# Five instruction orders and the buffer turns of an encoder layer, written anew

### Which function is being tuned?

```python
u = rmsnorm(x, norm_mix)
xl, gl, xp, gp, ml, mp = jnp.split(u @ w_in, SPLITS, axis=-1)      # w_in is 1024 x 5632
xc, new_conv = causal_conv(xl, conv_s, conv_w, conv_b)              # width 4
r = sigmoid(blockdiag(xc, w_rg_a) + b_a); i = sigmoid(blockdiag(xc, w_rg_i) + b_i)
a = exp(-8 * r * softplus(-lam)); h_t = a_t * h_(t-1) + sqrt(1 - a_t**2) * i_t * xc_t
pooled = trailing means over 2/4/8/16 frames of xp, minus xp       # 4 groups of 128 channels
pg = per-group map 128 -> 256 of pooled, * pool_scale
merged = sigmoid(ml) * h * silu(gl) + sigmoid(mp) * pg * silu(gp)
x = x + merged @ w_out
x = x + sigmoid(rmsnorm(x, norm_ple) @ w_ple_gate) * (p @ w_ple)
y = rmsnorm(x, final_norm)
```

### What does the change do?

All five lists keep their steps; their order changes, by 1 to 4 places in the mean and at most 28 (GpSimd's list; 10 on TensorE's). TensorE's list is the same for its first 19 steps, ScalarE's and GpSimd's for 14, VectorE's for 26, SP's for 9. All the buffers' turns are written anew with them. The amounts of work, the functions that emit the steps, and `ZEROS` and `PACED` (waits set by hand) are as before. The diff, cut:

```diff
@@ -30,466 +30,506 @@
 STEPS = {
     "pe": """
...
-        P.1.42 PG.14 P.1.15 CO.1.0 CO.1.1 CO.0.0 CO.0.1 CO.2.0 CO.2.1 FK.1.0 FK.1.1 P.1.43 PG.15 P.2.16 P.2.17 P.2.0
...
+        P.1.7 P.1.24 P.1.25 P.0.26 PG.5 P.0.27 P.0.42 PG.6 GI.14 GR.14 P.0.34 GR.15 GI.15 P.0.43 P.0.35 PG.12
+        PG.7 P.1.40 PG.13 P.1.41 P.1.34 P.1.27 P.1.35 PG.14 P.1.14 P.1.26 P.1.15 P.1.42 CO.2.0 CO.1.0 CO.1.1
+        CO.0.0 CO.0.1 CO.2.1 FK.1.0 P.1.43 PG.15 P.2.16 P.2.17 FK.0.0 P.2.0 CO.3.0 P.2.1 FK.0.1 FK.1.1 CE.1.0
+        CE.1.1 CE.0.0 CO.3.1 CE.0.1 P.2.8 CE.2.0 FK.2.0 FK.2.1 CE.2.1 P.2.9 P.2.2 GR.16 GI.16 P.2.3 GI.17 GR.17
...
     "act": """
...
-        SGP.15 TM.15 SQ.11 SG.14 WGS.2 TMP.14 WGS.0 SG.15 WGS.1 U2.1 SQ2.1 WGS.3 U2.0 SQ2.0 WGS.4 WGS.5 TMP.15 XPC.8
-        U2.2 XPC.9 XC.16 WGS.6 XI.16 WGS.7 XC.17 XI.17 XB.16 TC.1.0 XB.17 SQ2.2 TC.1.1 TC.0.0 TC.0.1 SQ3.1 SG.16 TC.2.0
...
+        SG.14 TMP.14 WGS.2 WGS.1 WGS.0 SG.15 TM.15 U2.1 SQ2.1 WGS.3 SQ2.0 WGS.4 WGS.5 U2.0 TMP.15 U2.2 XPC.9
+        XI.16 XPC.8 WGS.6 WGS.7 XC.16 XC.17 XI.17 XB.16 TC.1.0 TC.1.1 SQ2.2 TC.0.0 TC.0.1 SQ3.1 TC.2.0 SG.16
...
     "dve": """
...
-        MU.14 TMX.14 MA.7 MU.15 TMXP.14 MG.14 SC.14.0 XA.1.0 TMX.15 XA.1.1 U.11.0 XA.0.0 HM.14 XA.0.1 MA.14 SC.15.0
...
+        MA.6 HM.7 MU.14 TMX.14 MA.7 MU.15 TMXP.14 MG.14 XA.1.0 SC.14.0 XA.1.1 U.11.0 TMX.15 XA.0.0 XA.0.1
...
     "pool": """
-        LW.0.0 IOTA ONES NEG IDA IDS RA.0.0 RA.0.1 LW.0.1 RA.1.0 RA.1.1 RA.2.0 RA.2.1 RA.3.0 LW.0.2 RA.3.1 RA.4.0 RA.4.1
-        LW.0.3 RA.5.0 RA.5.1 LW.0.4 PH.0 PH.1 RA.6.0 PLZ.0 RA.6.1 PST.1 H.0 LW.0.5 LRG.0 LRG.1 RA.7.0 HT.0 RA.7.1 PH.4
-        H.1 HT.1 LW.0.6 LW.0.7 LW.0.8 PH.5 PH.2 H.2 HT.2 LW.0.9 PST.5 H.3 HT.3 H.8 HT.8 LW.0.10 H.9 HT.9 PH.3 H.10 HT.10
...
+        LW.0.0 IOTA ONES NEG IDA IDS RA.0.0 RA.0.1 LW.0.1 RA.1.0 RA.1.1 RA.2.0 RA.2.1 RA.3.0 LRG.1 RA.4.0 LW.0.2
+        RA.4.1 RA.3.1 LRG.0 LW.0.3 LW.0.4 RA.5.0 PH.1 PH.0 RA.5.1 PH.5 LW.0.6 RA.6.0 PH.2 PST.1 RA.6.1 RA.7.0
+        H.0 LW.0.7 LW.0.8 HT.0 H.1 PLZ.0 H.2 RA.7.1 HT.1 H.8 H.3 LW.0.5 HT.2 PH.4 HT.3 H.9 LW.0.9 HT.8 LW.0.10
+        H.11 HT.9 H.10 PH.3 LW.0.12 PST.5 LW.0.11 HT.10 H.4 HT.11 HS.0 LP.0 LP.1 PST.2 PH.6 LW.0.13 HS.1 LW.0.14
...
     "sp": """
...
-        LG3 LWG.0 LWG.1 TURN.9 TURN.8 TURN.10 LWG.2 LWG.3 LWG.4 LWG.5 TURN.11 TURN2.1 LC.2 TURN2.0 LWG.6 LWG.7 LW.1.4
...
+        WB.0.17 WB.0.19 WB.0.21 LG3 LWG.0 TURN.9 LWG.1 TURN.8 LWG.2 TURN.10 LWG.3 LWG.4 LWG.5 TURN.11 LC.2 LWG.6
+        TURN2.1 LWG.7 TURN2.0 WB.1.0 LX.12 LW.1.5 LW.1.4 TURN2.2 WB.1.1 LC.7 LW.1.6 LX.13 WB.1.2 WB.1.3 ST.1
...
     "xb": (
-        "x.0 x.6 x.9 xg.1 xg.5 x.12 y.4 x.17 y.11 y.13 y.17 x.30 y.24 y.30",
-        "x.1 x.7 x.8 xg.0 xg.4 xg.7 x.13 y.5 x.20 x.21 x.26 x.28 y.22 y.28",
-        "x.2 xw.0 x.10 xg.2 xg.3 xg.6 y.7 y.9 x.23 x.25 y.18 x.31 x.32 y.27",
-        "x.3 xw.1 x.11 y.2 y.6 x.19 x.22 y.14 x.24 y.19 x.29 y.23 y.29",
-        "x.4 y.0 x.14 x.15 x.16 y.10 y.15 x.27 y.20 y.26 y.31",
-        "x.5 y.1 y.3 y.8 x.18 y.12 y.16 y.21 y.25 y.32",
+        "x.0 x.6 y.0 x.14 x.15 y.11 x.23 x.25 y.18 x.30 y.25 y.28",
+        "x.1 xw.1 y.1 y.3 y.8 x.18 y.12 y.17 x.31 x.32 y.26 y.30",
+        "x.2 x.10 xg.2 xg.3 xg.6 x.12 y.5 x.17 x.19 x.22 y.14 y.16 y.20 y.29",
+        "x.3 x.7 xw.0 x.8 xg.1 xg.5 x.13 y.4 x.16 y.10 y.15 x.27 y.21 y.23 y.27",
+        "x.4 x.11 y.2 y.6 x.20 x.21 x.26 x.28 y.22 y.32",
+        "x.5 x.9 xg.0 xg.4 xg.7 y.7 y.9 y.13 x.24 y.19 x.29 y.24 y.31",
...
     "ring": (
...
-        "w.0.0 w.0.9 w.0.16 wg.0",
...
+        "w.0.0 w.0.9 w.0.17 wg.0",
         "w.0.1 w.0.10 w.0.20 wg.1",
-        "w.0.2 w.0.11 wg.2",
-        "w.0.3 w.0.12 wg.3",
+        "w.0.3 w.0.11 wg.2",
...
```

More of the change, by code:

```diff
@@ L42 @@
[L42 to L46, removed]
@@ new lines @@
+        PQ.0.17.2 TP.3.0 TP.3.1 PQ.0.16.3 TP.4.0 PQ.0.17.3 TP.5.0 P.0.0 P.0.9 P.0.1 P.0.8 TP.6.0 P.0.28 P.0.29
+        TP.7.0 P.0.2 P.1.16 P.1.17 GR.1 GR.0 GI.0 GI.1 P.0.3 P.1.0 P.1.1 GR.2 GI.2 P.1.8 P.1.28 GR.8 GI.3 GI.8
+        GR.3 P.1.2 P.1.9 GI.9 GR.9 P.0.10 P.1.29 P.1.3 GI.10 GR.10 P.0.30 P.0.18 P.0.20 P.0.19 P.0.11 P.1.18
+        GI.11 P.0.21 GR.11 P.0.31 P.0.36 P.1.20 P.1.36 P.1.19 P.0.37 P.1.10 PG.8 PG.0 P.1.21 P.1.37 PG.9 PG.1
+        P.1.30 P.1.11 P.0.4 P.1.31 P.0.5 P.1.4 P.0.13 P.0.12 GR.4 P.1.5 GI.4 P.0.22 P.0.32 P.0.23 P.0.33 P.0.38
@@ new lines @@
+        FK.5.0 CO.6.1 FK.5.1 CE.7.0 P.2.35 P.2.26 P.2.15 FK.6.0 FK.6.1 CE.6.0 P.2.27 CE.6.1 FK.7.0 CE.7.1 PG.20
+        FK.7.1 P.2.40 P.3.0 P.3.1 P.3.8 PG.21 P.2.41 P.3.9 GR.24 P.2.42 GI.24 P.3.28 P.2.43 GR.25 GI.25 PG.22
+        P.3.2 PG.23 P.3.3 P.3.10 P.3.29 CO.8.0 CO.8.1 GR.26 GI.26 GR.27 GI.27 P.3.11 P.3.30 P.3.16 P.3.18 P.3.31
+        P.3.19 P.3.17 CE.8.0 CE.8.1 FK.8.0 CO.9.0 FK.8.1 CO.9.1 P.3.37 PG.24 P.3.36 P.3.32 CO.10.0 P.3.33 PG.25
+        P.3.5 P.3.4 P.3.20 P.3.21 CO.10.1 CE.9.0 CE.9.1 FK.9.0 GI.28 GR.28 PG.26 FK.9.1 P.3.6 P.3.38 P.3.7 GR.29
@@ new lines @@
+        P.3.12 GI.29 P.3.39 P.3.13 GR.30 PG.27 CO.11.0 GI.30 P.3.34 P.3.35 CO.11.1 GR.31 GI.31 P.3.22 P.3.23
+        CE.10.0 PG.28 P.3.40 FK.10.0 P.3.24 PG.29 CE.10.1 CE.11.0 P.3.41 P.3.25 FK.10.1 FK.11.0 CE.11.1 P.3.14
+        FK.11.1 P.3.42 P.3.15 PG.30 P.3.26 P.3.27 P.3.43 PG.31 FK.12.0 P.4.0 P.4.16 P.4.1 P.4.2 FK.12.1 P.4.8
+        P.4.3 GI.32 GR.32 GI.33 GR.33 P.4.9 CO.12.0 CO.12.1 GR.34 GI.34 P.4.17 P.4.31 P.4.29 GI.35 P.4.30 P.4.28
+        GR.35 CE.12.0 CE.12.1 P.4.10 P.4.11 P.4.20 P.4.21 CO.14.0 FK.13.0 CO.13.0 CO.13.1 CO.14.1 CO.15.0
@@ new lines @@
+        FK.13.1 CO.15.1 PG.33 P.4.18 PG.32 P.4.19 CE.13.0 CE.13.1 P.4.4 P.4.5 P.4.12 P.4.36 P.4.37 P.4.32 P.4.13
+        P.4.33 P.4.22 GR.36 GI.36 GR.37 GI.37 P.4.14 P.4.23 P.4.15 P.4.6 P.4.7 P.4.38 CE.14.0 GR.38 PG.34 GI.38
+        CE.14.1 FK.14.0 FK.14.1 GR.39 GI.39 P.4.34 P.4.39 PG.35 P.4.35 CE.15.0 FK.15.0 PG.36 P.4.24 PG.37
+        CE.15.1 P.4.40 P.4.41 PG.38 P.4.25 PG.39 FK.15.1 P.5.0 P.5.16 P.5.1 P.5.17 P.5.8 FK.16.0 FK.16.1 P.4.26
+        P.4.27 P.5.28 GI.40 GR.40 P.4.42 P.4.43 GI.41 GR.41 P.5.9 P.5.29 P.5.2 P.5.3 CO.16.0 CO.16.1 P.5.10
@@ new lines @@
+        P.5.20 P.5.21 GR.43 GR.42 GI.43 GI.42 P.5.18 CE.16.0 CE.16.1 P.5.19 P.5.30 CO.17.0 CO.17.1 CO.18.0
+        CO.18.1 P.5.11 P.5.4 P.5.31 PG.40 P.5.5 P.5.12 P.5.36 P.5.37 PG.41 P.5.22 P.5.23 P.5.13 GR.44 GI.44
+        CE.17.0 GR.45 GI.45 FK.17.0 CE.17.1 P.5.6 FK.17.1 P.5.7 P.5.14 FK.18.0 P.5.32 CE.18.0 CE.18.1 P.5.15
+        FK.18.1 P.5.33 GI.46 P.5.38 PG.42 GR.46 PG.43 P.5.39 GI.47 GR.47 CO.19.0 FK.19.0 CO.19.1 P.5.25 PG.44
+        FK.19.1 P.5.24 P.5.34 P.5.40 P.6.16 P.5.35 CE.19.0 CE.19.1 P.6.17 P.5.26 P.5.27 P.5.41 FK.20.0 PG.45
@@ new lines @@
+        P.5.42 FK.20.1 PG.46 P.5.43 PG.47 P.6.8 P.6.9 P.6.0 P.6.1 CO.21.0 CO.21.1 P.6.10 P.6.11 P.6.28 CO.20.0
+        CO.20.1 P.6.29 P.6.2 GI.48 GR.48 GR.49 P.6.3 P.6.30 CE.20.0 CE.20.1 GI.49 CE.21.0 CE.21.1 FK.21.0 P.6.31
+        FK.21.1 GI.50 GR.50 P.6.20 GR.51 GI.51 PG.48 P.6.18 P.6.21 P.6.36 P.6.19 P.6.37 CO.22.0 CO.22.1 P.6.4
+        P.6.5 P.6.12 PG.50 P.6.13 PG.49 P.6.22 P.6.32 P.6.33 P.6.23 PG.52 P.6.6 P.6.38 P.6.7 GR.52 GR.53 GI.53
+        GI.52 P.6.26 P.6.39 P.6.14 P.6.15 GI.54 GR.54 P.6.34 GR.55 CE.22.0 P.6.25 GI.55 PG.53 PG.51 P.6.40
@@ new lines @@
+        P.6.24 FK.22.0 PG.55 CE.22.1 PG.54 FK.22.1 CO.23.0 P.6.41 CO.23.1 P.6.35 P.6.27 P.6.42 P.6.43 P.7.0
+        P.7.1 P.7.16 P.7.17 P.7.8 P.7.9 P.7.2 CO.24.0 CO.24.1 GR.56 GI.56 P.8.16 P.8.17 P.7.28 P.8.0 CE.23.0
+        GI.57 GR.57 P.8.1 P.7.3 FK.23.0 FK.23.1 GR.58 GI.58 CE.23.1 P.7.29 CE.24.0 P.7.10 P.7.11 CE.24.1 FK.24.0
+        FK.24.1 P.8.28 P.8.29 P.7.30 P.7.31 GR.64 P.8.8 GI.65 GI.64 GR.65 P.8.9 CO.25.0 GR.59 GI.59 P.8.2
+        CO.25.1 P.8.3 P.7.36 P.7.37 PG.56 P.7.18 PG.57 P.7.19 P.8.10 P.8.30 P.7.21 P.7.4 P.8.31 P.7.20 P.7.5
@@ new lines @@
+        GR.67 P.8.11 GR.66 GI.66 CE.25.0 GI.67 CE.25.1 P.7.13 P.7.12 FK.25.0 CO.26.0 FK.25.1 P.8.36 P.8.37
+        P.8.20 CO.26.1 P.8.21 P.7.32 GI.60 PG.65 GR.61 GR.60 P.7.33 P.7.6 GI.61 PG.64 P.7.7 P.7.39 P.8.18 P.7.38
+        P.8.19 CE.26.0 PG.59 PG.58 P.8.4 FK.26.0 P.8.5 P.7.22 CE.26.1 FK.26.1 P.8.12 P.8.13 PG.66 P.8.32 P.8.33
+        P.7.23 P.8.39 P.8.22 P.8.38 P.8.23 GI.62 GI.63 GR.63 GR.62 P.7.14 PG.67 GR.69 GR.68 P.8.6 P.7.15 GI.68
+        P.7.34 GI.69 P.8.7 P.7.35 P.7.40 PG.60 GI.70 P.7.24 GR.70 P.7.25 GR.71 FK.27.0 FK.27.1 GI.71 P.7.41
@@ L329 @@
-        "w.0.0 w.0.9 w.0.16 wg.0",
+        """w.0.4 w.0.13 w.0.19 w.1.2 w.1.8 w.1.12 w.1.21 w.2.6 w.2.12 w.2.14 w.2.18 w.3.0 w.3.9 w.3.11
+           w.3.14 w.3.19 w.4.3 w.4.7 w.4.10 w.4.14 w.4.20 w.5.4 w.5.7 w.5.10 w.5.20 w.6.4 w.6.7 w.6.11
+           w.6.14 w.7.13 w.6.19 w.7.18""",
+        """w.0.6 w.0.18 w.1.1 w.1.6 w.1.16 w.2.0 w.2.11 w.2.19 w.3.4 w.3.6 w.3.12 w.3.15 w.4.1 w.3.20
+           w.4.4 w.4.9 w.4.11 w.4.17 w.4.21 w.5.5 w.5.9 w.5.14 w.5.18 w.6.0 w.6.5 w.7.4 w.7.6 w.7.7 w.7.9
+           w.7.11 w.6.16 w.7.16 w.7.19""",
@@ new lines @@
+        """w.0.5 w.0.15 w.1.0 w.1.5 w.1.9 w.1.14 w.1.18 w.1.19 w.2.4 w.2.8 w.2.13 w.2.20 w.3.5 w.3.10
```

(100 more changed lines are left out.)

661 lines of the change are left out of this document (289 added, 372 removed), and 20 rows, old and new, of the table PLACES.

### What does the profiler show before the change?

One profiled execution on the slowest core, in us unless ns is written; L12 is line 12 of the kernel. 1 busy time (PEld: TensorE's weight loads), 2 busy tenths in 40 slices (PEclk: granted clock), 3 DMA queues, 4 the chain that ended last, 5 costly groups with the idle time before them and its releaser, 6 DMA issues.

```text
span 975.6 us, 17437 instructions; the slowest of 8 cores (966.3 to 975.6 us)
## 1 busy us (share of the span) xinstructions
...
## 2 busy tenths in 40 slices
...
GB/s 213 184 200 262 210 138 182 166 211 236 279 155 173 159 144 254 202 131 214 208 186 200 100 232 204 247 142 143 210 129 239 102 182 165 263 180 247 212 96 114
DMA packets 111072, 183.13 MB, mean 188 GB/s; under 512 B 65281, under 2 KB 69889, under 8 KB 110978
## 3 DMA queue, kind: packets, MB, share of 16 engines
...
q0 software_dynamic: 10224, 18.94, 14.0%
...
q10 hardware_dynamic: 146, 0.27, 0.1%
...
## 4 chain that ended last, share of the span: by engine, by line
PE 83%; DMA 5%; ACT 4%; issue 3%; DVE 2%; POOL 1%; SPq 1%; POOLq 0%; ACTq 0%; DVEq 0%
PE psum L889 55%; PE psum L940 10%; PE psum L931 10%; PE psum L908 3%; PE psum L949 2%; DMA xb<-xp 2%; DMA ring<-win_bf 1%; DMA wi<-w_rg 1%; PE psum L920 1%; DMA xb<-w_ple_gate 1%; DVE wk L1193 1%; POOL stat L1585 1%; ACT wpg L1148 0%; ACT wk L1053 0%; PE psum L899 0%
## 5 line engine op out<-in xcount | busy, mean ns | idle before, releaser
L889 PE MATMUL psum<-ut,ring 128*128 128x512 bf16 x2496 | 564.3, 380 | 4.3 <-DMA ut<-ub 2.7
L889 PEld LDWEIGHTS psum<-ut,ring 128*128 128x128 bf16 x2496 | 243.8, 98 | 297.2 <-issue 9.0
L1193 DVE SCALAR_TENSOR_TENSOR wk<-wk 128x512 f32<-128x512 f32 x231 | 154.0, 683 | 61.7 <-ACT wk L1045 19.6
L1193 DVE SCALAR_TENSOR_TENSOR wk<-xw,cvec,wk 128x512 f32<-128x512 f32 x171 | 124.2, 744 | 23.5 <-ACT wk L1022 18.6
L940 PE MATMUL psum<-wpg,u2t 128*128 128x512 bf16 x512 | 118.9, 379 | 1.4 <-ACT wpg L1148 1.3
L1580 POOL TENSOR_SCALAR stat<-stat 128x1 f32<-128x1 f32 x98 | 43.3, 443 | 264.5 <-ACT wk L1139 109.7
L931 PE MATMUL psum<-wout,mg 128*128 128x512 bf16 x512 | 117.0, 379 | 0.0
L1585 POOL TENSOR_TENSOR stat<-stat,negh 128x1 f32<-128x1 f32 x98 | 75.3, 770 | 8.9
L940 PEld LDWEIGHTS psum<-wpg,u2t 128*128 128x128 bf16 x512 | 49.6, 98 | 61.2 <-issue 2.7
L931 PEld LDWEIGHTS psum<-wout,mg 128*128 128x128 bf16 x512 | 49.5, 98 | 58.9 <-issue 1.2
L889 PE MATMUL psum<-ut,wpg 128*128 128x512 bf16 x304 | 70.2, 379 | 0.3 <-ACT wk L1027 0.3
...
## 6 DMA issues: line engine op xcount, KB each, us to landing
...
```

The source lines that it names most:

```text
L889: ins = e.matmul(bank[:, 0:n], lhsT=w[:, kc, o:o + 128], rhs=ut[:, kc, :], start=(kc == 0), stop=(kc == 7))
L1193: return e.scalar_tensor_tensor(out=out, in0=in0, scalar=scalar, in1=in1, op0=op0, op1=op1)
```

### How long did it take before?

| | |
|---|---|
| time, median of 3 runs | 974.75 us (972.4 to 976.13) |
| span of the profiled execution (slowest core, core 5) | 975.6 us |
| busy: TensorE, VectorE, ScalarE, GpSimd | 97%, 80%, 79%, 29% |
| TensorE idle, 0 to 60 us | 10.28 us |
| TensorE idle, 60 to 200 us | 0.37 us |
| TensorE idle, 200 to 230 us | 4.07 us |
| TensorE idle, 230 to 940 us | 2.29 us |
| TensorE idle, 940 us to the end | 9.5 us |
| mean granted TensorE clock, by core | 0.989 to 0.997 |

### What was predicted before the run?

TensorE, busy for 97% of the span, was taken to set the time, so only its idle time could change. The sum was 974.75 - 2.5 - 0.5 + 1 = 972.75 us; predicted 972.7 us, 966 to 981 in 8 cases of 10.

### Faster or slower?

Change in run time: +1.9%.

| | before | changed |
|---|---|---|
| time, median of 5 runs each | 975.08 us (972.4 to 1010.79) | 995.58 us (988.49 to 1013.5) |
| ratio | 1 | 1.019 [1.0164, 1.0216] |
| span of the profiled execution | 975.6 us | 987.0 us (core 6) |

The prediction was 972.7 us with a range to 981. The other four runs of the changed kernel took 988.49, 989.58, 995.58 and 997.03 us. In the last two a single core stands 6.1 and 10.7 us behind the next one; in the profiled run (988.49 us) none does.

The account below looks back on a forecast made before the run.

Parts of the forecast that it names:

- That TensorE sets the time: Whole kernel: TensorE is busy for 97% of the span, and the other engines have a fifth or more of it free.
- the new order can hardly gain more than 0.7%: TensorE between 60 and 940 us: it idles only 6.7 us there, so the gain is limited to about 0.7%.
- A gain of 2.5 us: 200 to 230 us: earlier gate-weight loads, side-by-side last scalings and an earlier block 1 residual save 2.5 of 4.07 us idle.
- A gain of 0.5 us from other small waits: TensorE's other small waits, outside the 200 to 230 us stretch: the new order may give 0.5 us.
- A cost of 1 us for the opening: Opening: GpSimd's reordered statistics and loads, the sixth weight pair behind four more loads, delay other work by 1 us.
- An opening that comes out 6 us worse, and 979 us: Opening: late block 3 statistics and sixth pair cost some 6 us net, giving 979 us; slower by over 0.5% had chance 0.25.

### Why was the prediction wrong?

The changed kernel is 1.9% slower, 995.58 against 975.08 us, because TensorE waited more often on every core (17 to 22 times between 60 and 940 us, against 6 to 8 before; up to 940 us it idles 21.15 us in the mean of six cores, against 12.23) and one transfer came too late on some. No single cause carries it: there are three that were shown by putting them back, none of them a third of the loss, and a remainder of 0.7%, larger than any of the three, that is argued and not shown.

1. **One load on the slowest core, about 5 us.** The last row of the output weights was issued at 171.86 us before (core 5). In the changed list it stands behind a pair of input weights that waits for its buffer, and was issued at 182.49 us (core 6). Here are GpSimd's rows of the kernel before and then of the changed one:

```profile
171.86 0.78 POOL L1603 DMA_DIRECT2D wout<-w_out  x1 [3.98 <-DVE wk L1193]
176.58 0.53 POOL L1590 DMA_DIRECT2D ring<-w_in  x1 [3.94 <-PE psum L920]
```

```profile
181.41 1.08 POOL L1630 DMA_DIRECT2D ring<-w_in  x1 [9.21 <-DVE mg L1233]
182.49 0.54 POOL L1643 DMA_DIRECT2D wout<-w_out  x1
```

   Most cores just make it: on core 6 the load lands 10.1 us later, at 192.6 us, and the first output projection starts at 193.04 us without a wait. On single cores TensorE stood for it, 9.6 and 11.1 us in two kernels with the same place in the list. With that one step moved ahead the kernel took 987.84 us, 1.0141 [1.0125, 1.0156] against 1.019 [1.0164, 1.0216], and no core was left behind. With the two other causes already mended, the same move took the kernel from 1.0139 [1.0123, 1.0156] to 1.007 [1.0058, 1.0083]. The changed kernel's own profiled run has no core that waits there; the two runs of 995.58 and 997.03 us have no trace, so that their lagging core waited for this load is concluded from the kernels beside it.

2. **The waits behind the opening, about 5 us from ten places.** With ten steps moved, each by one to seven places, the changed kernel took 989.71 us (1.0138 [1.0099, 1.0177]), and the middle one of its eight cores 979.4 us in place of 983.8, a steadier number than the slowest. With the order of the opening put back first, the same moves took the ratio only from 1.0158 to 1.0139, and the middle core from 980.3 to 976.8 us. Two examples from the changed kernel, core 6. ScalarE, then TensorE, around 80 us:

```profile
79.23 0.57 ACT L1118 ACTIVATE xpw<-psum 128x512 f32<-128x512 f32 x1
80.94 1.28 ACT L1085 ACT_TABLE_LOAD   x1 [1.14 <-PE psum L948]
...
83.35 0.59 ACT L1118 ACTIVATE xpw<-psum 128x512 f32<-128x512 f32 x1
```

```profile
82.37 0.38 PE L948 MATMUL psum<-xcb,wa 128*128 128x512 bf16 x1
84.08 2.10 PE L929 MATMUL psum<-ut,ring 128*128 128x512 bf16 x9 [1.33 <-ACT xpw L1118]
```

   Two copies out of PSUM stood together before (ScalarE, core 5 of the kernel before):

```profile
75.73 1.07 ACT L1078 ACTIVATE xpw<-psum 128x512 f32<-128x512 f32 x2
```

   Now the second stands behind a sigmoid, which waits 1.14 us for its gate product, and its table load; the bank comes free late and TensorE stands 1.33 us. With the copy moved back that wait was gone, and one of 0.78 us came up at the next step. The Trainium skill, page "PSUM — Partial Sum Buffer", section "Engine vs sequencer instructions", says that ScalarE's queue is strictly first in, first out; the trace agrees, with the copy behind that 1.14 us wait. The other example is VectorE, and behind it TensorE:

```profile
693.61 1.28 DVE L1233 SCALAR_TENSOR_TENSOR xb<-xb,stat,g3bc 128x1024 f32<-128x1024 f32 x1 [1.02 <-POOL stat L1625]
...
698.73 0.69 DVE L1304 TENSOR_TENSOR mg<-mg,wk 128x512 bf16<-128x512 bf16 x1
```

```profile
697.79 0.59 PE L929 MATMUL psum<-ut,ring 128*128 128x512 bf16 x2
699.78 1.46 PE L971 MATMUL psum<-wout,mg 128*128 128x512 bf16 x6 [1.40 <-ACT wk L1067]
```

   A final normalization, which nothing waits for soon, waits 1.02 us for its statistics ahead of the merge of the next block, and the output projection, by its code, waits for all eight merges of its tile. The profile puts this wait down to an activation of ScalarE that ended at 699.75 us, but by its code the projection doesn't wait for that one; the last thing it needs, the merge, ended at 699.42, after TensorE's idle time began at 698.38. In the kernel with the ten moves, one of which puts the normalization behind the merges, TensorE has no wait at that projection on any core.

3. **The opening, about 3 us.** With the steps of the first 60 us alone in their old order the kernel took 988.18 us (1.0158 [1.0115, 1.0201]), and the middle core 980.3 us in place of 983.8. By the change TensorE's idle time there had gone from 8.10 to 10.64 us in the mean of six cores.

With all three mended the time is 980.61 us, 1.007 [1.0058, 1.0083]: 1.2 of the 1.9% are accounted for by experiment, 11.7 of 18.5 us at 974. Singly the three give 4.8, 5.1 and 3.1 us by the ratios, the last two with intervals that overlap that of the changed kernel. The rest, 0.7%, is argued from the traces alone: with these mended TensorE still idles 5.86 us between 230 and 940 us in the mean of six cores, against 3.01 before, and 1.28 against 0.36 from 60 to 200 us. Its waits from 60 to 940 us became shorter and not fewer, 16 to 22 on a core, as steps that weren't moved now wait and some waits came up only when others went. The new lists leave less room everywhere: taking, for each step of TensorE between 60 and 940 us that has something new to wait for, the end of the step before it less the time at which the last thing it needs was ready, the median on core 1 fell from 4.13 to 2.46 us, and the steps with under 1 us of room went from 61 of 668 to 127 of 562. With all three mended it is 2.51 us, and 121 of 567.

The prediction, step by step:

- That TensorE sets the time held: it is busy for 96% of the longer span. That the new order can hardly gain more than 0.7% bounds a gain only; a loss has no such bound. The other engines were set aside because they have a fifth of the time free, but they work just ahead of TensorE (the 2.46 us of room above), and a step in the wrong place makes it wait however idle the engine is over the span.
- A gain of 2.5 us, from the 4.07 us of idle time between 200 and 230 us, by loading the seventh row of the gate weights earlier, failed in its size: in the mean of six cores 0.3 us was gained (0.76 to 0.44). The mechanism was there, that load no longer holds the path. But the 4.07 us belonged to core 5 in that execution. TensorE on core 0 of the kernel before, the columns being stretch, length, busy time and matmuls, granted clock, DMA share and GB/s:

```profile
200.00:230.00 30.00, 30.00 (x141) 1.00 0.77 212
```

   Here nothing was to be had, and four of the cores look like this. On core 5 itself the 4.07 us were read as one stretch with one cause, but 2.7 of them were a wait for a transposed block of x, at 204.51 us; the gate weights cost 1.3 us, so 2.5 were not to be had there either (TensorE's waits on core 5, us in total, times, longest):

```profile
PE psum L889 <- DMA ut<-ub: 2.7, 1, 2.7
PE psum L940 <- ACT wpg L1148: 1.3, 1, 1.3
```

- A gain of 0.5 us from other small waits had the wrong sign. They cost 5.5 us between 230 and 940 us and 1.2 us between 60 and 200, in the mean of six cores. This is the step that failed most: only two places of the diff were read as costs or gains, and the moves everywhere else in the five lists were taken as a wash, without a reason.
- A cost of 1 us for the opening was right in direction and too small: 2.5 us of idle time, about 3 us of time when it was put back. The sixth weight pair stands behind five more loads, not four, and was asked for 14.8 us later; how much of the 3 us is its share was not tried alone.
- An opening that comes out 6 us worse, and 979 us, was offered as the strongest way to a slower kernel. The opening is a sixth of the loss, and the time came out beyond 979 us all the same. What was missed was the load of the last output-weight row, which stands in the same list of GpSimd, moved behind a step that waits; only single cores pay for it, and the metric is the slowest core.
